# Swapping the first transfers of two queues: x and the small constants of a decoder block

### What is the reference?

```python
mod = jax.nn.silu(c) @ w_ada[layer] + b_ada[layer]
sh_m, sc_m, gt_m, sh_f, sc_f, gt_f = jnp.split(mod[:, None, :], N_MOD, axis=-1)
h = rmsnorm(x, norm_mix_g[layer]) * (1 + sc_m) + sh_m
proj = h @ w_in[layer]
...
att = dsa_attention(qa, ka, va, qi, ki, wi)
ret = retention_group(qr, kr, vr, gr)
mixed = jnp.concatenate([att, ret.astype(att.dtype)], axis=-1) @ w_out[layer]
x = x + gt_m * mixed
h = rmsnorm(x, norm_ffn_g[layer]) * (1 + sc_f) + sh_f
x = x + gt_f * peer_ffn(h, w_pq[layer], sub_keys[layer], u_emb[layer], v_emb[layer])
...
return rmsnorm(x, norm_final_g)
```

### What does the change do?

SyncE's first transfer is x instead of the constants; ScalarE's first transfer is the constants instead of x. Semaphores, tiles, sizes and all that follows in both queues stay.

```diff
         @block.sync
         def _(sp):
-            sp.dma_start(own[:], own_in).then_inc(own_loaded, 16)
+            sp.dma_start(h[:].rearrange("p k t -> p (k t)"), xT[:, 0:KC * T]).then_inc(x_loaded, 16)
             for n in range(N_UNITS):
                 if n >= RING:
...
-            e.dma_start(h[:].rearrange("p k t -> p (k t)"), xT[:, 0:KC * T]).then_inc(x_loaded, 16)
+            e.dma_start(own[:], own_in).then_inc(own_loaded, 16)
             e.wait_ge(own_loaded, 16)
             e.activation(c_tmp[:], owned("c"), ACT.Exp, scale=-1.0).then_inc(c_exp, 1)
             e.wait_ge(distance_ready, 1)
```

### Where does the old version spend its time?

How to read it: one execution, slowest core, us unless ns; L and a number is a source line. 1 busy time by engine, 2 the same in 40 slices (tenths; PEclk the granted TensorE clock), 3 DMA queues, 4 the chain that set the end, 5 groups by cost and what they waited for, 6 DMA issues and landing times.

```text
span 281.5 us, 3259 instructions; the slowest of 8 cores (279.6 to 281.5 us)
## 1 busy us (share of the span) xinstructions
PE 165.2 (59%) x1256; PEld 80.8 (29%) x1256; DVE 155.8 (55%) x389; ACT 37.6 (13%) x93; POOL 39.5 (14%) x47
## 2 busy tenths in 40 slices
PE   0760069995999999966458344407433333333963
PEld 0640046434543464443134112201000000000731
DVE  2389953099954986733030860799545444454442
ACT  2340030000104010132002001221000000000020
POOL 3000000000000000000000275207523432000120
PEclk9996559997999999988659855755555555555697
DMA  6999999999999999999999999999999999999980
GB/s 157 305 325 352 334 344 339 343 338 342 346 340 340 327 341 339 331 339 341 336 347 343 341 338 328 332 340 340 338 332 346 342 341 341 340 329 333 315 292 27
DMA packets 13423, 91.08 MB, mean 324 GB/s; under 512 B 1664, under 2 KB 2064, under 8 KB 2656
## 3 DMA queue, kind: packets, MB, share of 16 engines
q1 hardware_dynamic: 7632, 52.71, 55.1%
q0 software_dynamic: 5344, 36.01, 38.0%
q10 hardware_dynamic: 432, 2.16, 2.7%
HBM read 90.74 MB, written 0.13 MB: 323 GB/s over the span
## 4 chain that ended last, share of the span: by engine, by line
DMA 55%; PE 21%; DVE 12%; another core or an unknown queue 7%; issue 3%; ACT 1%; SPq 1%; DVEq 0%
DMA ring<-stream 30%; DMA ring<-experts,eid 23%; PE ps L810 10%; DVE ring L486 4%; DMA ring<-gate_whole 2%; PE ps L1043 2%; PE ps L1029 2%; PE ps L1006 1%; PE ps L993 1%; SPq L302 1%; DVE shared L723 1%; PE ps L818 1%; ACT shared L342 1%; DVE h L496 1%
## 5 line engine op out<-in xcount | busy, mean ns | idle before, releaser
L1043 PE MATMUL ps<-ring,lhs 128*32 128x256 f32 x256 | 32.8, 601 | 52.5 <-DVE lhs L714 52.2
L324 POOL DMA_INDIRECT ring<-experts,eid x32 | 34.1, 1064 | 197.4 <-DVE eid L675 156.2
L723 DVE CUSTOM_DVE_ANT_0 shared<-ring,shared 128x1024 f32<-128x1024 f32 x32 | 39.2, 1226 | 39.2 <-DMA ring<-experts,eid 39.0
L810 PE MATMUL ps<-ring,h 128*128 128x512 f32 x128 | 56.2, 595 | 0.0
L486 DVE CUSTOM_DVE_ANT_0 ring<-ring,c_row 128x1024 f32<-128x1024 f32 x40 | 46.6, 1221 | 9.5 <-DMA ring<-stream 9.5
L810 PEld LDWEIGHTS ps<-ring,h 128*128 128x128 f32 x128 | 23.8, 190 | 28.2 <-issue 28.1
L1043 PEld LDWEIGHTS ps<-ring,lhs 128*32 128x32 f32 x256 | 7.1, 135 | 76.5 <-issue 75.8
L436 ACT ACTIVATE gelus<-dots 128x1 f32<-128x1 f32 x32 | 6.5, 203 | 80.6 <-DVE dots L723 80.6
L342 ACT ACTIVATE shared<-ps 128x512 f32<-128x512 f32 (+1 forms) x16 | 7.8, 516 | 68.5 <-PE ps L818 24.0
L1006 PE MATMUL ps<-ring,hfT 128*32 128x256 f32 x128 | 9.7, 445 | 5.4 <-DMA ring<-stream 5.4
L647 DVE MAX8 val<-shared 128x8 f32<-128x128 f32 x4 | 1.1, 286 | 20.9 <-ACT shared L342 20.9
(11 more groups left out here) (210 smaller groups left out, 168.6 us busy)
## 6 DMA issues: line engine op xcount, KB each, us to landing
ring<-stream SPq DMA_DIRECT2D x50, 1024.0 KB, 32.9
ring<-gate_whole POOLq DMA_DIRECT2D x3, 512.0 KB, 8.9
h<-xT ACTq DMA_DIRECT2D x1, 1024.0 KB, 7.4
h<-keys_in ACTq DMA_DIRECT2D x1, 1024.0 KB, 12.1
ring<-experts,eid POOLq DMA_INDIRECT x32, 34.3
ring<-gate_halves POOLq DMA_DIRECT2D x2, 256.0 KB, 4.2
kiwi<-kiwi_in POOLq DMA_DIRECT2D x1, 288.0 KB, 11.7
tab<-tables SPq DMA_DIRECT2D x1, 192.0 KB, 28.1
```

The costliest lines, as they stand in the source:

```text
L324: pool.indirect_dma_start(out=unit(n)[:], out_offset=None, in_=experts, in_offset=bass.IndirectOffsetOnAxis(ap=eid[:, j:j + 1], axis=0)).t ...
L723: e.tensor_tensor_reduce(u_prod, unit(n)[:, 0:D], h_spread, 1.0, 0.0, ALU.mult, ALU.add, dots[:, j:j + 1]).then_inc(dot_ready, 1)
L810: last = e.matmul(ps[:, banks[c], :], h[:, k, P * c:P * c + P], block_w, start=(k == 0), stop=(k == KC - 1))
L1043: last = e.matmul(ps[quarter(dq), EXPERTS, 0:DQ], lhs[j % LHS_RING][:], unit(n)[:, first:first + DQ], start=(j == 0), stop=(j == N_GATHERS ...
```

### What were the times without the change?

| | before |
|---|---|
| time, median of 3 runs | 284.05 us (283.6 to 284.3) |
| span of the profiled execution, slowest core | 281.5 us |
| spans of the 8 cores | 279.6 to 281.5 us |
| PE busy | 165.2 us (59%) |
| DVE busy | 155.8 us (55%) |
| ACT busy | 37.6 us (13%) |
| moved by the DMA engines | 91.08 MB, mean 324 GB/s |
| chain that ended last | DMA 55%, PE 21%, DVE 12% |

### What did the forecast say?

The prediction took the kernel as bound by its transfers almost to the end; its only term, the rate at the start, gave 284.05 - 0.1 = 283.9 us, 8 times in 10 between 282.8 and 284.9.

### What happened to the run time?

Slower: a run takes 0.67% more time than it did.

| | before | after |
|---|---|---|
| time, median of 11 runs each | 283.6 us (282.91 to 284.3) | 285.6 us (283.18 to 287.03) |
| ratio | | 1.0067 (1.0050 to 1.0084) |
| profiled execution: span, slowest core | 281.5 us | 283.1 us (its time: 285.12) |

The kernel became slower by 0.67%, about 1.9 us. Its runs also spread more: 3.9 us from the lowest to the highest, against 1.4.

What follows compares the result with a forecast made beforehand.

Steps and rivals of the forecast that it cites:

- The kernel is bound by its transfers almost to the end.: Whole kernel: 16 DMA engines fully busy at 341 GB/s from 35 to 70 us; the change adds and removes no byte.
- Both queues have work from 0.75 us on in either order, so the pair is served in the same few microseconds.: First transfers on SyncE and ScalarE: swapping x and constants leaves the stream's first unit landing within some tenths.
- What x gains is off the path.: At the start: x landed at 8.2 us, TensorE takes it at 11.46; with 3.3 us slack, 1 or 2 us earlier buys nothing.
- VectorE's first multiply waits for the stream, about 2 us after c is spread, so constants late by 1 us are mostly absorbed.: VectorE's first multiply at 13.68 us waits for the stream's first unit; c's spreading is over about 2 us before.
- The rate at the start, worth 0.1 us.: From 2 to 4 us, 206 against 341 GB/s lost 0.8 us; the swap might return or cost about 0.2 of it.
- The rival: constants 3 us late, 1 us at the end, 285.1 us.: Constants beside x land 3 us late, VectorE frees first ring slots late: 285.1 us; slower by over 0.3% had chance 0.13.

### Why was the prediction wrong?

The main cause of the 1.9 us: the change makes the small constants land 3.0 to 5.4 us later, because x's packets are already flowing when theirs start and each small packet then waits for a large one. On a core whose granted clock is 0.81 instead of 1.00 in the middle of the kernel, the compute chain that begins with them does not catch up; the gathers start late and the transfers run dry. The constants took 2.7 to 4.5 us from issue before the change and 6.3 to 8.5 us after it. Put back at the head of SyncE's queue, with x still ahead of the stream there, they took 1.7 to 2.3 us and the kernel 284.05 us, a ratio of 1.001 (0.999 to 1.003) to before.

1. **The kernel is bound by its transfers almost to the end.** True of the kernel before, and it hid how thin the margin was. The stream hands over to the gathers, and these need the names of the experts, the end of one long chain through VectorE and TensorE that begins with the constants. On core 5, the slowest after the change, that chain ended 6 us later (GpSimd waited for it 156.9 us before and 162.9 us after), the stream ran dry, and the DMA engines moved 263 instead of 341 GB/s for 14 us. Of the 6 us a small part is the clock alone: with the constants early and the same clock of 0.81 this core waited 157.8 us.

2. **"Both queues have work from 0.75 us on in either order, so the pair is served in the same few microseconds."** This is the step that failed. 10.5 KB in 144 packets are quick alone and slow in company, and in either kernel the two transfers were issued within 0.01 us of each other. Before the change 22 to 114 packets of the constants had moved by 2.5 us, against at most 12 of x. After the change 8 to 16 packets of x had moved by then and at most one of the constants, and they landed 3.0 to 5.4 us later. When x was held back by 0.9 us, with the queues as changed, all packets of the constants went through between 1.5 and 2.5 us and they landed 1.7 us after issue. So it is which packets come first at the engines, not ScalarE's queue. (Why an issue 0.01 us later brings the first packet so much later was not tried.) The Trainium skill, DMA: Bandwidth & Descriptors, section Queues, rings and completion order, says that each DMA engine goes round-robin over the queues that have work, a packet at a time. The trace agrees after the change: 31 packets of the constants against 30 of x in one microsecond. Before the change it shows no such turns: 63 against 29 from 2.5 to 3.5 us on the same core. That uneven share let the constants through sooner, and its reason is not shown.

3. **"What x gains is off the path."** Right in its conclusion: with x on SyncE and the constants early the time is that of before. But x gained nothing at all; it took 6.3 to 7.9 us from issue over the cores before and 6.1 to 8.3 us after.

4. **VectorE's first multiply waits for the stream, about 2 us after c is spread, so constants late by 1 us are mostly absorbed.** The slack was about 1 us and not 2, since ScalarE's copy of the spread c took 1.02 us of it; that is still enough for the 1 us. The lateness was sized wrongly. On the core that was read the spreading of c started 3.0 us later and the first multiply 2.0 us later (13.68 to 15.66); over the eight cores the multiply moved by 1.5 to 3.7 us.

5. **The rate at the start, worth 0.1 us.** This was the only term of the sum, an assumed share of a 0.8 us loss, and nothing came: from 2 to 4 us the cores moved 188 to 282 GB/s before and 182 to 289 after.

6. **The rival: constants 3 us late, 1 us at the end, 285.1 us.** This was the mechanism, and 0.13 was far too low a chance for it. Its end was also sized too low, 1 us where 1.9 were measured, and looked for in VectorE's ring slots instead of the gathers' names. On cores with a granted clock of 1.00 from 84 to 105 us the lateness is made up, since TensorE has time to spare there: on core 2 it was idle 8.4 us of the stretch from 105 to 140 us before the change and 5.6 us after, and cores 0 to 3 end at 279.4 to 280.9 us, no later than before (280.4 to 281.5 us). On cores at 0.81 there it is mostly not: TensorE was busy 33.3 to 34.5 of 35 us, and the three with the latest names (165.8 to 166.6 us) end at 282.1 to 283.1 us. The fourth had them at 163.5 us and lost nothing, 279.4 us. The lower clock alone costs nothing that shows: with the constants early, four cores at 0.81 had their names by 163.3 us and end at 280.4 to 281.8 us. It takes both, and the time is that of the slowest of eight cores. The mean clocks of all 11 runs after the change bear it out, with a line drawn afterwards at 0.73: of 88 core spans the 37 with a mean of 0.73 or more end by 282.2 us, and of the 51 below 17 end later, up to 284.9 us. In 19 runs of the kernel before, the latest ends of the two kinds are 282.5 and 282.8 us.

What stays open: why some cores are at 0.81 in an execution. In the one profile of the kernel before no core was, from 84 to 105 us. But it needs no late constants: two kernels with early constants, at 284.05 and 284.19 us, had it on four and on two cores. Their cores at 0.81 had means of 0.702 to 0.714 over the whole run, and in 19 runs of the kernel before 57 of 152 cores had 0.714 or less, so it probably had it too.

### What carries over to other kernels?

A kernel whose DMA engines are full all the time can still lose by a late compute chain, at any point where the next transfers need a result of that chain; look up how early that result is on the slowest core before calling the start harmless. A small transfer that a chain waits for should have its packets through before a large one begins in any queue, and not only stand in a queue of its own. Here it took 2.7 to 4.5 us when issued 0.01 us ahead of the large one on another queue, 6.3 to 8.5 us when issued 0.01 us behind it, and 1.6 to 2.3 us when the large one stood behind it in its queue or was held back 0.9 us.

### What did the runs show of the hardware that had not been expected?

A second queue gave the small transfer no protection. Beside x, 10.5 KB took 2.7 to 4.5 us when its packets came first and 6.3 to 8.5 us when x's did; behind x on ScalarE's queue and beside the stream, 14.5 to 16.1 us; issued alone beside the stream, 9.6 to 11.2 us; with nothing ahead of it or beside it, 1.6 to 2.3 us.

TensorE's granted clock had, besides 0.50 (1.2 GHz) and 1.00 (2.4 GHz), a steady 0.81 between these two levels, also in windows of 0.5 us. On core 5 after the change it fell from 1.00 between 86 and 87 us, in the middle of back-to-back L810 matmuls (the projections), and on core 4 in the same microsecond; cores 6 and 7 fell together between 81 and 82 us. The L810 matmuls of core 5:

```profile
L810 PE MATMUL ps<-ring,h x128: 592/698/1061, 50.6 to 133.8; 128*128 128x512 f32 x128
```

592 ns is the duration at 1.00, 1061 at 0.50, and 698, the median, at 0.81.

The Trainium skill, TensorE: Matmul & The Clock Gate, section Seeing it yourself, states that beside half and full there is a third state, in which a current limit takes a whole die to 13/16 of the full clock, 1.95 GHz. The value agrees with the 0.81 of the traces. The whole die does not: from 96 to 105 us cores 4 and 5 were at 0.81 and cores 6 and 7 of the same die at 1.00 both with x held back and with both transfers on ScalarE, and the reverse with the constants issued after x had landed. Here the lower clock came by pairs of cores, and the measurement decides. What starts it in this kernel is open.
